# Attention of two layers split: the first tile ahead of the experts, the rest inside them

**Trace summary.** The page is one execution under the profiler, slowest core; times in us unless marked ns, Lnnn a source line. Parts: engine busy times, 40 slices in busy tenths (PEclk is TensorE's granted clock), DMA queues, the critical chain, the costliest instruction groups (busy, mean ns, idle before and its releaser), DMA issues.

```text
span 2512.0 us, 41570 instructions
## 1 busy us (share of the span) xinstructions
PE 1696.4 (68%) x15972; PEld 993.3 (40%) x15972; DVE 1564.3 (62%) x4298; ACT 653.2 (26%) x1669; POOL 792.0 (32%) x832
## 2 busy tenths in 40 slices
PE   7999987876667444334499999888666774433334
PEld 6556876654333100000065568766443431000000
DVE  3644156566767787878636531655666667778785
ACT  2423033331313222222333221333222222222222
POOL 0121022333443444444202110232334334444442
PEclk9999998979777655555699999999887876555556
DMA  6134849999999999999742358599999999999996
GB/s 217 66 119 178 318 188 417 417 407 419 419 420 416 415 415 416 420 410 418 323 156 73 131 177 300 236 418 416 412 418 419 419 418 420 414 416 413 418 416 271
DMA packets 156805, 852.78 MB, mean 339 GB/s; under 512 B 19312, under 2 KB 39280, under 8 KB 72640
## 3 DMA queue, kind: packets, MB, share of 16 engines
q0 software_dynamic: 95280, 677.24, 65.2%
q1 hardware_dynamic: 61328, 172.89, 18.7%
HBM read 843.35 MB, written 6.71 MB: 338 GB/s over the span
## 4 chain that ended last, share of the span: by engine, by line
DMA 39%; PE 23%; DVE 10%; PEld 7%; issue 7%; POOL 4%; PEldq 4%; ACT 3%; DVEq 2%; SPq 0%; ACTq 0%; POOLq 0%
DMA MIX_RINGS<-in_peer_uv_dram,IDX 17%; DMA WQKV_E<-in_peer_uv_dram,IDX 16%; PE ps L749 7%; DMA W<-in_peer_uv_dram,IDX 6%; PEld ps L817 4%; PEldq L992 4%; PE ps L1039 3%; PE ps L767 3%; POOL MIX_RINGS L698 2%; POOL W L698 2%; DVE MIX_RINGS L1603 2%; PE ps L755 2%; DVEq L1444 1%; ACT DG L1241 1%; PE ps L777 1%
## 5 line engine op out<-in xcount | busy, mean ns | idle before, releaser
L698 POOL DMA_INDIRECT MIX_RINGS<-in_peer_uv_dram,IDX x400 | 444.9, 1112 | 774.2 <-PEq L992 455.0
L990 PE MATMUL ps<-MIX_RINGS,DG 32*32 32x512 f32 x6400 | 450.6, 888 | 300.7 <-ACT DG L1241 277.7
L990 PE MATMUL ps<-W,DG 32*32 32x512 f32 x2912 | 293.5, 942 | 351.6 <-ACT DG L1241 341.8
L1603 DVE CUSTOM_DVE_ANT_0 MIX_RINGS<-MIX_RINGS 128x1024 f32<-128x1024 f32 x224 | 269.2, 1224 | 94.4 <-DMA MIX_RINGS<-in_peer_uv_dram,IDX 89.0
L698 POOL DMA_INDIRECT W<-in_peer_uv_dram,IDX x182 | 200.0, 1099 | 394.6 <-PEq L992 323.2
L1603 DVE CUSTOM_DVE_ANT_0 MIX_RINGS<-MIX_RINGS,WQKV_E 128x1024 f32<-128x1024 f32 x176 | 212.9, 1224 | 160.7 <-DMA MIX_RINGS<-in_peer_uv_dram,IDX 154.5
L1241 ACT ACTIVATE DG<-eyes,WV 128x32 f32<-128x32 f32 x640 | 153.1, 309 | 517.0 <-DVEq L1616 517.0
L990 PEld LDWEIGHTS ps<-MIX_RINGS,DG 32*32 32x32 f32 x6400 | 70.3, 123 | 511.7 <-ACT DG L1241 345.0
L990 PEld LDWEIGHTS ps<-W,DG 32*32 32x32 f32 x2912 | 43.3, 127 | 520.1 <-ACT DG L1241 410.7
L1235 ACT ACTIVATE GV<-AV 128x4 f32<-128x4 f32 x160 | 32.8, 205 | 789.9 <-DVEq L1604 789.8
L817 PE MATMUL ps<-HT,W 128*128 128x192 f32 x768 | 152.6, 362 | 69.7 <-issue 47.7
(11 more groups left out here) (276 smaller groups left out, 2774.1 us busy)
## 6 DMA issues: line engine op xcount, KB each, us to landing
W<-in_merge_w_dram SPq DMA_DIRECT2D x40, 1024.0 KB, 4.9
W<-in_merge_w_dram SPq DMA_DIRECT2D x60, 512.0 KB, 12.9
WQKV_E<-in_qkv_w_dram SPq DMA_DIRECT2D x16, 1536.0 KB, 7.3
W<-in_query_w_dram SPq DMA_DIRECT2D x16, 1024.0 KB, 12.6
W<-in_w_in_dram SPq DMA_DIRECT2D x12, 1024.0 KB, 11.1
W<-in_query_w_dram SPq DMA_DIRECT2D x20, 512.0 KB
W<-in_out_w_dram SPq DMA_DIRECT2D x8, 1024.0 KB, 14.1
MIX_RINGS<-in_peer_uv_dram,IDX POOLq DMA_INDIRECT x400, 16.2
```

The source lines that it names most:

```text
L698: pool.indirect_dma_start(UV[r], None, table, bass.IndirectOffsetOnAxis(IDX[:, n % 2, j:j + 1], 0))\
L990: pe.matmul(ps[o:o + QUAD, n:n + 512], w[a:a + QUAD, :], v[a:a + QUAD, d * 512:(d + 1) * 512], start=p == BEGIN_T[t] * GROUP, stop=False, ...
L1603: dve.tensor_tensor_reduce(u, u, HN[t], 1.0, 0.0, ALU.mult, ALU.add, AV[:, j:j + 1])
```

**Old kernel.**

| what | before |
|---|---|
| median of 3 runs | 2518.44 us (2517.7 to 2521.26) |
| profiled execution, its own time | 2513.77 us |
| span of its profile | 2512.0 us |
| busy: PE, PEld, DVE | 1696.4, 993.3, 1564.3 us |
| busy: ACT, POOL | 653.2, 792.0 us |
| moved by DMA | 852.78 MB, mean 339 GB/s |
| DMA's share of the chain that ended last | 39% (PE 23%, DVE 10%) |

**Reference program.**

```python
# layer, cut
h = rmsnorm(x, norm1_g); z = h @ w_in
q, k = rotary(qf), rotary(kf)                    # 8 heads, 2 maps of 64 each
s = q k^T / 8, masked by chunks of 64            # the sample also sees 256 cached keys
p = softmax(s); p = p[map 0] - lam * p[map 1]
yc = rmsnorm(p @ v, subln_g) * (1 - lam_init)
m = g0 * (ya @ proj_a) + g1 * (yb @ proj_b) + g2 * (yc @ proj_c)
x = x + m @ w_out
x = x + peer(rmsnorm(x, norm2_g))
# peer, cut
idx, gate = top 16 of product keys for each row and head
act = gelu(einsum('nd,nhkd->nhk', x, u[idx]))
out = einsum('nhk,nhkd->nd', gate * act, v[idx])
```

**Change tried.** The attention of the first prompt tile is done by pairs of heads, at the old place, with the projection weights of each head loaded once for this tile alone. The second prompt tile and the sample are moved into the first tile's expert steps, in eight parts, one a step: a part is the second tile or the sample of one pair of heads. In steps 0 to 5 TensorE also projects one head for these two tiles, from weights that are loaded a second time in halves; heads 0 and 1 are projected ahead of step 0. Step 8 normalizes the results. The 16 chunks, which stood ahead of step 0 (three) and in steps 0 to 12 (one each), now stand in steps 9 to 16, two a step, and no weight block is kept for them, so that all eight are loaded. The output projection stands in steps 17 and 18, two blocks a step. The sample's projection of a pair of heads, whose two halves were interleaved, is now done one head after the other. The ring has eight slots up to pick 48 instead of ten.

```diff
-JOIN = [0] * 10 + [84, 160]
+JOIN = [0] * 8 + [48, 49, 50, 88, 160]
...
-KEPT = 2
-BLOCK_OF = [KC - KEPT + i if i < KEPT else i - KEPT for i in range(KC)]
...
-OUT_STEP = CHUNKS - 2
-TURN_STEP = OUT_STEP + GB + 2
+PAIRS = HEADS // 2
+PARTS = 2 * PAIRS
+END_STEP = PARTS
+CHUNK_STEP = PARTS + 1
+OUT_STEP = CHUNK_STEP + KC
+TURN_STEP = OUT_STEP + 3
...
+                for h in range(HEADS):
+                    if h >= 2:
+                        sp.wait_ge(*za_ps.at(l, h - 1))
+                    sp.dma_start(WQKV[h % 2].rearrange("p c n -> p (c n)"), qkv_w[l, h]).then_inc(qkv_in[h % 2].sem, 16)
...
+                def qkv_half(j):
+                    if j >= 3:
+                        sp.wait_ge(*qb_used.at(l, j - 2))
+                    else:
+                        for i in ((0,), (0, 1), (1, 2))[j]:
+                            sp.wait_ge(*w_used[i].at(l, FF_USES[i] + GB))
+                    n = KC // 2 * 3 * HW
+                    sp.dma_start(QB[j % 3], qkv_w[l, j // 2][:, j % 2 * n:(j % 2 + 1) * n]).then_inc(qb_in[j % 3].sem, 16)
+                def caches(g):
+                    if g:
+                        sp.wait_ge(*ob_ps.at(l, 2 * g))
+                    for par in range(2):
+                        h = 2 * g + par
+                        sp.dma_start(CK[par], past_k[l, h]).then_inc(cache_in.sem, 16)
+                        sp.dma_start(CV[par], cache_v[l, 0, :, h].rearrange("(t p) e -> p t e", p=P))\
+                            .then_inc(cache_in.sem, 16)
...
+                for j in range(3):
+                    qkv_half(j)
+                caches(0)
+                query_half(0)
+                qkv_half(3)
                         query_half(s // 4 * 2 + s % 4)
-                    if 2 * KEPT <= s + AHEAD + 1 < CHUNKS:
-                        chunk_weights(s + AHEAD + 1)
-                    if 0 <= s - OUT_STEP + 1 < GB:
-                        rest_out(s - OUT_STEP + 1)
+                    if s + 2 < HEADS:
+                        qkv_half(2 * (s + 2))
+                        qkv_half(2 * (s + 2) + 1)
+                    if s % 2 == 0 and 0 < s < PARTS:
+                        caches(s // 2)
+                    if 0 <= s + 1 - CHUNK_STEP < KC:
+                        chunk_weights(2 * (s + 1 - CHUNK_STEP))
...
+            def first_qkv(l, h):
+                pe.wait_ge(*qkv_in[h % 2].at(l, h // 2 + 1))
+                if h >= 2:
+                    pe.wait_ge(*za_ev.at(l, h - 1))
+                for c in range(KC):
+                    i = pe.matmul(bank(h % 2, 0, 3 * HW), HT[:, c, 0:P], WQKV[h % 2][:, c, :],
+                                  start=c == 0, stop=c == KC - 1)
+                i.then_inc(za_ps.sem, 1)
...
+            def rest_qkv(l, h, parts=(0, 1)):
+                g, par = divmod(h, 2)
+                for part in parts:
+                    n = 2 * h + part
                     if n >= 2:
-                        pe.wait_ge(*z_ev.at(l, n - 1))
-                for c in cs:
-                    if t < 2:
-                        i = pe.matmul(bank(n % 2, 0, 3 * HW), HT[:, c, t * P:(t + 1) * P], WQKV[par][:, c, :],
-                                      start=c == 0, stop=c == KC - 1)
-                        if c == KC - 1:
-                            i.then_inc(z_ps.sem, 1)
-                    else:
-                        for k in range(2):
-                            i = pe.matmul(bank(n % 2, 0, 3 * HW)[k * CHUNK:(k + 1) * CHUNK],
-                                          HT[:, c, SEQ:SEQ + DEC_SEQ], WQKV[k][:, c, :],
-                                          start=c == 0, stop=c == KC - 1, skip_group_check=True)
-                            if c == KC - 1:
-                                i.then_inc(z_ps.sem, 1)
+                        pe.wait_ge(*zb_ev.at(l, n - 1 if h < 2 else n))
+                    elif part == 0:
+                        pe.wait_ge(*xa_ps.at(l, GB))
+                    for k in range(2):
+                        if part == 0:
+                            pe.wait_ge(*qb_in[(2 * h + k) % 3].at(l, (2 * h + k) // 3 + 1))
+                        w = QB[(2 * h + k) % 3].rearrange("p (c n) -> p c n", c=KC // 2)
+                        for c in range(KC // 2):
+                            x = HT[:, k * KC // 2 + c, :]
+                            if part == 0:
+                                to, x = bank(4, 0, 3 * HW), x[:, P:SEQ]
+                            else:
+                                to = bank(5 if h < 2 else 4, 0, 3 * HW)[par * CHUNK:(par + 1) * CHUNK]
+                                x = x[:, SEQ:TOK]
+                            i = pe.matmul(to, x, w[:, c, :], start=k == c == 0, stop=k == 1 and c == KC // 2 - 1,
+                                          skip_group_check=True)
+                        if part == 1:
+                            i.then_inc(qb_used.sem, 1)
+                            if k == 1:
+                                pe.drain().then_inc(zb_ps.sem, 1)
+                    if part == 0:
+                        i.then_inc(zb_ps.sem, 1)
...
+            def rest_values(l, u):
+                g = u // 2
+                pe.wait_ge(*pb_ready.at(l, u + 1))
+                for b in range(4 if u % 2 == 0 else 3):
+                    x = PRB[:, 0, b // 2, b % 2 * P:(b % 2 + 1) * P] if u % 2 == 0 else PRS[:, 0, b * P:(b + 1) * P]
+                    m = pe.transpose(bank(5, b * P, (b + 1) * P), x, ident[:, :])
+                m.then_inc(ptb_ps.sem, 1)
+                pe.wait_ge(*ptb_ev.at(l, u + 1))
+                if u % 2 == 0:
+                    for i in range(2):
+                        pe.matmul(bank(6, i * P, (i + 1) * P), PTB[:, i, 0:P], V0[:, 2 * g + i, :], start=True, stop=False)
+                        m = pe.matmul(bank(6, i * P, (i + 1) * P), PTB[:, i, P:2 * P], ZV[g % 2][:, i, :],
+                                      start=False, stop=True)
+                    m.then_inc(ob_ps.sem, 1)
+                else:
+                    pe.matmul(bank(5, 3 * P, 4 * P), PTB[:, 1, 0:P], ZS[g % 2][:, 0, 2 * HW:3 * HW],
+                              start=True, stop=False, skip_group_check=True)
...
-                for h in range(HEADS):
-                    head(l, h)
+                for g in range(PAIRS):
+                    if g + 1 < PAIRS:
+                        first_qkv(l, 2 * g + 2)
+                    first_turns(l, g)
+                    if g + 1 < PAIRS:
+                        first_qkv(l, 2 * g + 3)
+                    if g:
+                        first_probs(l, g - 1)
+                    first_attention(l, g)
+                    if g:
+                        first_values(l, g - 1)
+                pe.wait_ge(*za_ev.at(l, HEADS))
+                gate(l, 0, 0)
+                first_probs(l, PAIRS - 1)
                 gate(l, 0, 1)
+                first_values(l, PAIRS - 1)
                 gate(l, 0, 2)
...
-                chunk(l, 0, [0])
+                rest_qkv(l, 0)
                 norm_turn(l, 1, [0])
                 pe.wait_ge(*nt_ev.at(l, (TILES + 1) * TURNS))
                 for k in range(2):
@@ -1122,13 +1274,13 @@
                 first_scores(l, 0)
                 for k in range(2):
                     first_queries(l, 1, k)
-                chunk(l, 0, [1])
+                rest_qkv(l, 1, [0])
                 first_scores(l, 1)
-                chunk(l, 1)
+                rest_qkv(l, 1, [1])
                 for k in range(2):
                     first_queries(l, 2, k)
-                chunk(l, 2)
                 first_scores(l, 2)
+                rest_turns(l, 0)
                 for s in range(GROUPS):
                     if s == BEGIN_T[1]:
@@ -1136,8 +1288,18 @@
                         pe.wait_ge(*x_done.at(l, 1))
...
-                    if s + AHEAD < CHUNKS:
-                        chunk(l, s + AHEAD)
+                    if s < PARTS:
+                        rest_attention(l, s)
+                        if s + 2 < HEADS:
+                            rest_qkv(l, s + 2)
+                        rest_values(l, s)
+                        if s + 1 < PARTS:
+                            rest_turns(l, s + 1)
+                    if s == END_STEP:
+                        rest_branch_turns(l)
+                    if 0 <= s - CHUNK_STEP < KC:
+                        chunk(l, 2 * (s - CHUNK_STEP))
+                        chunk(l, 2 * (s - CHUNK_STEP) + 1)
                     experts(l, s)
...
-                    if 0 <= s - OUT_STEP < GB:
-                        rest_output(l, s - OUT_STEP)
+                    if 0 <= s - OUT_STEP < 2:
+                        rest_output(l, 2 * (s - OUT_STEP))
+                        rest_output(l, 2 * (s - OUT_STEP) + 1)
...
+            def rest_maxima(l, u):
+                dve.wait_ge(*sb_ps.at(l, u + 1))
+                if u % 2 == 0:
+                    s = pair_scores(5, 4 * P).rearrange("p m (i n) -> p m i n", i=2)
```

(148 more changed lines are left out.)

622 lines of the change are left out of this document (362 added, 260 removed).

**Predicted.** TensorE was taken to set the pace ahead of the experts and in steps 0 to 18; some 118 us lost against 87 us saved made 31 us a layer, 62 us in all: 2580 us, range 2485 us to 2660 us.

**Effect.** The edit cost 6.5% of the run time.

| | before | after |
|---|---|---|
| median of 4 runs | 2518.07 us (2517.06 to 2521.26) | 2682.43 us (2681.45 to 2683.62) |
| ratio, 95% interval | | 1.0652 (1.0639 to 1.0666) |
| profiled execution, its own time | 2513.77 us | 2683.62 us |
| span of its profile | 2512.0 us | 2681.7 us |
| busy: PE, DVE | 1696.4, 1564.3 us | 1765.5, 1517.2 us |

A forecast was written before the change was run, and what follows sets the result against it.

The forecast's parts named there:

- the earlier start: Ahead of the experts: one tile's attention there instead of all makes them start earlier, saving about 87 us a layer.
- the longer expert steps: Steps 0 to 18: TensorE's work rises to 365 us from 267 us, plus 45 us of exposed waits.
- the exposed waits: Steps 0 to 18: the parts chain their work through three engines in order, adding 45 us a layer.
- what the ring gives back: The ring of slots for gathered rows fills during the longer steps and gives back about 25 us a layer.
- the second reading of the weights: Projection weights loaded again, 17.8 MB or 43 us a layer at 418 GB/s, claimed to lie inside the longer steps' time.
- A rival to the chain: Experiments' theory for the parts' steps: TensorE's work sets them; leaving out the parts saves about 56 us; no chance given.
- The chain in its plain form: Experiments' theory: the parts' serial chain through in-order engines sets the steps; early experts' weights save 64 to 80 us.

**Why the prediction was right in direction and wrong in size.**

The forecast was slower, 2580 us, within 2485 us to 2660 us; the kernel took 2682.4 us, against 2518.1 us. The direction and the reason for it held: the attention moved to a place without room for it. The size was 62 us in the forecast and 164 us on the chip. What failed is the size of three terms of the sum, each of them too hopeful: of the 56 us by which the first layer lost more than forecast, 16 us are the earlier start, 18 us the longer expert steps, in which the exposed waits were put at 45 us and measured 108 us (in part made up by less TensorE work than was put in), and 22 us what the ring gives back.

**The main cause.** The first layer starts its experts 71 us earlier and then loses 160 us in steps 1 to 19, of it 102 us in the steps that hold the attention of the second tile and the sample. These eight attention parts stand in the first tile's expert steps 0 to 7, and there engines that take their work in order run a part's scores, maxima, exponentials, normalization, turned (transposed) probabilities and values, then the experts' weights, then the experts, one behind the other. Steps 1 to 8 took 218.5 us of the first layer instead of 116.2 us, with TensorE busy for 62% and the DMA engines, full before (1.02), at 0.59. Runs with pieces taken away, one after the other, split these 102 us of the first layer:

- 27.5 us are two waits for projection weights. SyncE's queue held a block of query weights ahead of them, which waits for products of the step before. With the order of the two exchanged, steps 1 to 8 took 191.0 us and the kernel 2634.1 us.
- 53.8 us are the attention parts with their waits. With them left out on all engines as well, steps 1 to 8 took 137.2 us and the kernel 2525.7 us. In these steps TensorE's busy time fell by 35.2 us (130.2 us to 95.0 us), VectorE's by 28.3 us and ScalarE's by 29.5 us. No engine's work alone makes up the 53.8 us, so the engines had waited for one another.
- 15.7 us are three quarters of the projection's products for six heads. With those left out too, steps 1 to 8 took 121.5 us and the kernel 2490.1 us, with the DMA engines at 0.99.
- 5.3 us remain; there the transfers are the limit again.

The split depends on the order: with the products taken away first, they made 28.5 us (191.0 us to 162.5 us) and the parts 41.0 us.

**Forecast: about 87 us a layer are saved ahead of the experts.** The first branch did start 90.1 us earlier (249.41 us to 159.30 us). But step 0 ended only 70.9 us earlier (77 us in the second layer, counted from the end of the first). The estimate missed what the change puts between: the projection of head 0 for the two other tiles, 10.7 us on TensorE where 5.2 us of chunk products stood; the rotation of a pair in GpSimd's queue ahead of the first gather (the first experts are chosen at 261.5 us), which started 74.5 us earlier (346.11 us to 271.56 us); and the first part inside step 0. The rotation could not simply be put behind: with five gathers ahead of it the kernel took 14 us more than with SyncE's order alone, since a store of keys behind the gathers then took 12.6 us instead of 3.1 us, and its buffer's next use waited.

**Forecast: TensorE's work sets steps 0 to 18, 365 us and 45 us of waits, against 267 us.** The sum was close by luck: 410 us were forecast, and two errors nearly cancelled. The same 19 steps, timed as steps 1 to 19, took 423.9 us after (292.4 us to 716.3 us) and 263.4 us before. But TensorE was busy for 315.8 us of that (134.8 us, 139.9 us and 41.1 us in the three stretches), 49 us less than its work was put at, and in the other 108 us, where 45 us of waits were put, it ran no products: in the parts' steps alone it idled for 84 us of 219 us. The queue's 27 us were unseen and the chain's waits undervalued. Steps 6 and 7, in which nothing is projected, took 24.5 us and 21.0 us, against 12.6 us and 16.9 us before. Leaving out the parts saved 108 us in both layers, where TensorE's busy time in these steps fell by 35 us a layer.

The projection is the place where TensorE's work did count: with three quarters of its products left out beside the exchanged order, steps 1 to 5 lost 5.8 us each for 8.1 us of products. Before, the sample's projection of a pair ran both heads' halves in turn, 32 products in 5.36 us (at 127.11 us in the chain of before); after, one head's 16 products take 5.37 us. The Trainium skill, TensorEngine Tiling (Array Packing), section Tiling Modes, says that tiles of the array work independently and can load and multiply in parallel. The trace agrees: twice the products took the same time when the halves alternated.

**Forecast: the ring that fills meanwhile gives back about 25 us.** The ring of slots for gathered rows gave back 3.2 us: steps 20 to 32 took 138.0 us instead of 141.2 us. Some transfers had come ahead, since the DMA engines' share in the first 44 us of these steps was 0.89, against 1.01 before; but the steps became hardly shorter, and why stays open, as no run took this term apart.

**Forecast: the second reading of the weights lies inside that time.** It does in the parts' steps, which leave the DMA engines at 0.59. It does not behind them. The 16 chunks of gate and branch work for the two other tiles stand behind the parts, whose results the branches need and whose buffers take the chunks' weights, so that steps 9 to 17 hold two chunks a step and all their weights: 154.1 us instead of 118.1 us, with the DMA engines at 1.01 and TensorE busy for 139.9 us of 154 us. Steps 18 and 19 hold the output blocks that stood in four steps, 51.3 us instead of 29.1 us. These 58 us a layer are nearly as much as the 71 us won, and no run with parts or products left out made them smaller (in all of them steps 9 to 17 took 154 us to 159 us). So with both left out, the kernel was still only 26 us faster than before (2490.1 us against 2516.0 us measured beside it), and not twice 71 us. Whether TensorE or the DMA engines set steps 9 to 17 stays open; no run took one of the two loads away.

Put together, in us: the forecast for a layer was 87 won, 143 lost and 25 given back, 31 lost in all; measured in the first layer were 71 won, 160 lost and 3 given back, 87 lost with roundings. The weights' order alone would have brought the time, 2634 us, into the range.

A rival to the chain, that the step is set by TensorE's products, was refuted in its plain form by leaving out the parts, which saved 108 us where that rival gave 56 us. The chain in its plain form failed too: putting the experts' weights ahead of the turned probabilities saved 10 us, where 64 us to 80 us were expected. TensorE then waited 3.3 us for ScalarE's copy at another point of the loop. Exchanging two pieces of the loop through three in-order engines shortened it little here. Whether it would be shorter with the second half of a part moved into the next step, so that two parts are under way, was not tried.

**What to carry to other kernels.**

Work moved off a critical stretch is paid for at its new place: ask there how long its chain through the engines is, not only how busy each engine is, and add what it displaces from that place. In a step of in-order queues, a dependent chain and a block of products can largely add up: here 5.8 us of every 8.1 us of products were paid, and only the rest lay in the chain's waits. And read the issuing queue in order too: a load that is free to go stands behind one that waits.

**What the runs showed of the hardware.**

TensorE's idle time was paid for again at its end. After the 12.9 us wait for weights, in which TensorE was nearly idle, 16 products of the second tile took 8.22 us; the same 16 of the next head, which came without such a wait (at 343.40 us), took 5.41 us. The view by stretch has the granted clock for the two (the last three columns are clock, DMA share and GB/s), a mean of 0.66 between its two levels, 1.2 GHz and 2.4 GHz, and 1.00. The line between them is the sample's 16 products right behind the slow ones, already at 1.00:

```profile
313.00:321.00 8.00, 8.00 (x16) 4.08 (x16) 0.00 (x0) 0.00 (x0) 0.00 (x0) 0.66 0.16 65
321.00:327.00 6.00, 5.36 (x17) 2.11 (x16) 0.00 (x0) 0.55 (x2) 1.45 (x4) 1.00 0.26 69
...
343.40:349.00 5.60, 5.40 (x16) 2.93 (x16) 4.95 (x10) 2.10 (x9) 0.00 (x0) 1.00 0.96 394
```

The change of ScalarE's function ahead of the experts' weights cost 1.28 us in the loop each time (eight times 1283 ns in the run with SyncE's order alone); in the run with the experts' weights put early, the next instruction stands at once behind it (365.36 us to 366.65 us). The Trainium skill, ScalarE: Activation LUTs, section What ACT_TABLE_LOAD costs, gives 1283 ns for the load, which the trace shows, and a drain of 1380 ns more, which the trace does not show here: the measurement decides.

A store of 128 KB issued by GpSimd behind five gathers of 1 MB took 12.6 us to land; issued ahead of them it took 3.1 us. ScalarE's copy into the stored buffer waited 6.2 us for it.
